# Low-half score matmuls on 64 of the array's 128 rows, neighbouring chunks on different halves

### What does this kernel compute?

```python
def attend(q, K, V, Fq, Fk, q_pos, k_pos):
    ...
        s = jnp.einsum('bqhd,bkhd->bhqk', qblk, K, preferred_element_type=jnp.float32) * scale
        s = s + fblk[..., None] - fkT
        mask = k_pos[None, :] <= pblk[:, None]
        s = jnp.where(mask[None, None], s, -jnp.inf)
        p = jax.nn.softmax(s, axis=-1)
        return jnp.einsum('bqhk,bkhd->bqhd', p.astype(V.dtype), V)
```

### Which lines change?

Keys of even chunks of 512 keep their high part on partitions 0 to 63; those of odd chunks now have it on 64 to 127. The low queries are multiplied by the 64 rows of high keys alone; the product of low queries and low keys is no longer computed. Chunks are scored in twos: first the high-query matmuls of both (with the mask product), then the two low-query matmuls, the first on rows 0 to 63 and the second on rows 64 to 127, into different banks. A tile with one or three chunks has one chunk without a partner.

```diff
@@ split_step
             if kind == KIND_K:
-                high(slot[:, :, 0, :], k_raw[h % 2][:, tiles, :]).then_inc(q_hi, 1)
+                top, low_half = c % 2, 1 - c % 2
+                high(slot[:, :, top, :], k_raw[h % 2][:, tiles, :]).then_inc(q_hi, 1)
                 pool.wait_ge(q_hi, h * 4 + c + 1)
-                pool.tensor_tensor(slot[:, :, 1, :], k_raw[h % 2][:, tiles, :], slot[:, :, 0, :].bitcast(F32),
+                pool.tensor_tensor(slot[:, :, low_half, :], k_raw[h % 2][:, tiles, :], slot[:, :, top, :].bitcast(F32),
                                    ALU.subtract).then_inc(split_done, 1)
@@ score
-            at = h * NQD + q_before(j) + n
-            after(pe, s_taken, at - 2)
-            b, nb = quads(j)[n]
-
-            cols = max(nb, 2) * P
-            keys = ks[h % 2][:, b * P:b * P + cols]
-            out = ps_s[:, at % 3, 0:cols]
-            pe.matmul(out, q_h[:, (4 * h + c) % NQC, j % 4, :], keys, start=True, stop=False)
-            if b + nb == j + 1:
-
-                pe.matmul(ps_s[:, at % 3, (nb - 1) * P:nb * P], ident_b[:, :], mask_b[:, :],
-                          start=False, stop=False)
-            pe.matmul(out, q_l[:, (4 * h + c) % NQC, j % 4, :], keys, start=False, stop=True).then_inc(scored, 1)
+            if n % 2 == 1:
+                return
+            both = range(n, min(n + 2, len(quads(j))))
+            for i in both:
+                at = h * NQD + q_before(j) + i
+                after(pe, s_taken, at - 2)
+                b, nb = quads(j)[i]
+                cols = max(nb, 2) * P
+                pe.matmul(ps_s[:, at % 3, 0:cols], q_h[:, (4 * h + c) % NQC, j % 4, :],
+                          ks[h % 2][:, b * P:b * P + cols], start=True, stop=False)
+                if b + nb == j + 1:
+                    pe.matmul(ps_s[:, at % 3, (nb - 1) * P:nb * P], ident_b[:, :], mask_b[:, :],
+                              start=False, stop=False)
+            for i in both:
+                at = h * NQD + q_before(j) + i
+                b, nb = quads(j)[i]
+                cols = max(nb, 2) * P
+                rows = slice(HD * (i % 2), HD * (i % 2) + HD)
+                pe.matmul(ps_s[:, at % 3, 0:cols], q_l[rows, (4 * h + c) % NQC, j % 4, :],
+                          ks[h % 2][rows, b * P:b * P + cols], start=False, stop=True).then_inc(scored, 1)
```

### What does the profiler show before the change?

The page is one execution under the profiler, slowest core; times in us unless marked ns, Lnnn a source line. Parts: engine busy times, 40 slices in busy tenths (PEclk is TensorE's granted clock), DMA queues, the critical chain, the costliest instruction groups (busy, mean ns, idle before and its releaser), DMA issues.

```text
span 1568.1 us, 24740 instructions
## 1 busy us (share of the span) xinstructions
PE 1514.4 (97%) x9212; PEld 1339.2 (85%) x9212; DVE 892.2 (57%) x2145; ACT 654.6 (42%) x1379; POOL 455.7 (29%) x736
## 2 busy tenths in 40 slices
PE   8999999999999999999999999999998899998999
PEld 8997878878899899998888888888887787777887
DVE  4333112242444423224888988988987788787663
ACT  5443121121211201114977877877876444432220
POOL 2110005555400000113444444444433345322221
PEclk9999999999999999999999999999999999999999
DMA  4533123122100201312233233232323656633442
GB/s 160 154 108 97 49 83 105 47 74 75 56 33 20 71 19 38 75 30 50 50 70 70 52 68 67 54 68 63 54 86 124 206 197 219 236 119 138 161 155 88
DMA packets 177288, 144.65 MB, mean 92 GB/s; under 512 B 103887, under 2 KB 136560, under 8 KB 177168
## 3 DMA queue, kind: packets, MB, share of 16 engines
q1 hardware_dynamic: 174656, 134.08, 29.2%
q10 hardware_dynamic: 2448, 8.91, 1.4%
q0 software_dynamic: 64, 0.07, 0.1%
HBM read 106.50 MB, written 36.53 MB: 91 GB/s over the span
## 4 chain that ended last, share of the span: by engine, by line
PE 70%; DVE 9%; POOL 7%; issue 6%; ACT 4%; DMA 4%; SPq 0%; POOLq 0%; DVEq 0%; ACTq 0%
PE banks L949 18%; PE banks L943 13%; PE banks L2612 8%; PE banks L1581 6%; PE banks L1572 4%; PE banks L1567 3%; POOL in_h_rstd L521 3%; PE banks L1597 3%; PE banks L1598 3%; POOL in_out L526 2%; PE banks L2058 2%; PE banks L1550 2%; PE banks L2039 2%; ACT pa_s_ring L1421 2%; DVE in_out L779 1%
## 5 line engine op out<-in xcount | busy, mean ns | idle before, releaser
L943 PE MATMUL banks<-in_w_hi,in_xt_hi 128*128 128x512 f32 (+1 forms) x680 | 240.7, 354 | 3.6 <-DVE in_w_lo L677 1.8
L943 PE MATMUL banks<-in_w_hi,in_xt_lo 128*128 128x512 f32 (+1 forms) x680 | 238.1, 350 | 0.0
L943 PE MATMUL banks<-in_w_lo,in_xt_hi 128*128 128x512 f32 (+1 forms) x680 | 237.3, 349 | 0.0
L1471 DVE CUSTOM_DVE_ANT_0 pa_s_ring<-banks,pa_f_b 128x512 f32<-128x512 f32 (+2 forms) x320 | 193.1, 603 | 35.6 <-PE banks L1572 32.3
L1519 DVE TENSOR_TENSOR pa_pt_lo<-banks,pa_pt_hi 128x512 fp32r<-128x512 f32 (+2 forms) x320 | 193.0, 606 | 21.0 <-ACT pa_pt_hi L1450 18.4
L949 PE MATMUL banks<-in_xt_hi,in_w_hi 128*128 128x384 f32 (+1 forms) x576 | 194.2, 337 | 5.6 <-DVE in_w_lo L677 5.4
L949 PE MATMUL banks<-in_xt_hi,in_w_lo 128*128 128x384 f32 (+1 forms) x576 | 190.0, 330 | 0.0
L949 PE MATMUL banks<-in_xt_lo,in_w_hi 128*128 128x384 f32 (+1 forms) x576 | 189.6, 329 | 0.0
L1450 ACT ACTIVATE pa_pt_hi<-banks 128x512 fp32r<-128x512 f32 (+2 forms) x320 | 166.6, 534 | 54.1 <-PE banks L1581 53.1
L1581 PE MATMUL banks<-ident,pa_s_ring 128*128 128x128 f32 x1088 | 174.0, 275 | 9.6 <-DVE pa_pt_lo L1519 4.3
L1597 PE MATMUL banks<-pa_pt_hi,pa_vs 128*128 128x256 f32 x576 | 163.6, 300 | 0.4 <-DVE pa_parts L1499 0.3
(11 more groups left out here) (298 smaller groups left out, 2918.4 us busy)
## 6 DMA issues: line engine op xcount, KB each, us to landing
sa_k_c<-in_cache_k_dram SPq DMA_DIRECT2D x8, 2048.0 KB, 9.1
sa_v_c<-in_cache_v_dram SPq DMA_DIRECT2D x8, 2048.0 KB, 8.2
in_w_raw<-in_w_in_dram SPq DMA_DIRECT2D x40, 256.0 KB, 4.0
out_dram<-in_out SPq DMA_DIRECT2D x34, 256.0 KB, 2.0
out_dram<-op_x ACTq DMA_DIRECT2D x17, 512.0 KB, 3.1
op_x<-in_x_prompt_dram SPq DMA_DIRECT2D x16, 512.0 KB, 3.9
in_x<-in_x_prompt_dram SPq DMA_DIRECT2D x14, 512.0 KB, 3.6
pa_f_b<-scratch_f SPq DMA_DIRECT2D x28, 256.0 KB, 5.2
```

Of the source, the lines that this page charges most:

```text
L943: mm = pe.matmul(ps[:, u % NBANK, 0:n], tile_of(xa, t)[:, k, :], wa[:, k, c0:c0 + n], start=(k == 0 and q == 0), stop=(k == KT - 1 and q = ...
L1471: done = dve.tensor_tensor_reduce(scores_of(j)[:, b * P:(b + nb) * P], ps_s[:, (h * NQD + at) % 3, 0:nb * P], f_b[h % 2][:, b * P:(b + nb) ...
```

### How long did it take before?

| | |
|---|---|
| median of 3 runs | 1571.77 us (1565.47 to 1574.16) |
| profiled execution: own time | 1569.85 us |
| profiled execution: span | 1568.1 us |
| TensorE matmul busy | 1514.4 us (97%) |
| VectorE busy | 892.2 us (57%) |
| ScalarE busy | 654.6 us (42%) |
| low-half score matmuls (L1572) | 320, 127.4 us busy |
| high-half score matmuls (L1567) | 320, 138.0 us busy |

### What was predicted before the run?

TensorE was taken to bound prompt attention, busy 497.8 of 515 us. Trips of 58 us less 25 us of overlap gave +33 us, shaded to +26 us on 1572 us: 1598 us, range 1550 to 1626 us.

### Did it help?

The kernel now needs 2.3% more time.

| | before | after |
|---|---|---|
| median | 1569.32 us | 1605.38 us (1603.12 to 1605.89) |
| ratio | | 1.0227, 95% interval 1.0206 to 1.0247 |
| profiled span | 1568.1 us | 1604.1 us |

A forecast was written before the change was run, and what follows sets the result against it.

The forecast's parts named there:

- hoped-for overlap: In prompt attention's scores, 128 pairs of low-half matmuls may run together, saving at best 25 us.
- 0.39 us for a trip: Sample stage: extra time into 16-row matmuls and back to 128 rows; taken as 0.3 us for 192 low-half groups, 58 us.
- one of the two reasons the prediction gave for taking less: Some low-half groups already stand near another change of kind; part of why 0.3 us was taken instead of 0.39 us.
- the second partner's load hides beside the first: In low-half pairs, the second matmul's weight load can hide beside the first; part of why 0.3 us was taken.
- for what the waits hide: Net of pauses and overlap in prompt attention, shaded from +33 us to +26 us.
- scoring in twos: Scoring two chunks at once asks VectorE to free its bank a slot earlier, worth a few microseconds at most.
- The room left to VectorE: In the 515 us of prompt attention VectorE is busy for 418.1 us, leaving some 97 us of room.

### Why the forecast of a slower kernel was right, and where its sum was off

- The main cause is the pause at each change between whole-height (128-row) and half-height (64-row) weights. With chunks in twos over all 128 rows the kernel took 1574.8 us. With 64-row low-half matmuls that all use one half, and so didn't overlap, it took 1624.7 us: 49.9 us for 192 groups of them, 0.26 us for a trip to 64 rows and back. With 96 rows instead of 64, and half of low queries times low keys left out, it took 1575.2 us, so a row count other than 128 has no price of its own; half the height has.
- How the pause works shows in the weight loads. With all rows a load runs some 0.2 us ahead of its matmul, beside the one in flight. At a change it starts with its own matmul: mask to low took 0.160 us where it was 0.039, and after a high-half matmul of 512 columns the step to the low half is 0.326 us where it was 0.229 us. The load behind is late too: the value matmul follows the low-half pair after 0.429 us instead of 0.236 us, and its own second after 0.223 us instead of 0.117 us. The Trainium skill, TensorEngine Tiling (Array Packing), Key Properties, says "Mode switching requires drain". The traces agree in that loads no longer run ahead at a change; whether the array is empty then they can't show, as the ends of matmuls are modelled. Its section Available Configurations has row tilings of 128, 64 and 32 rows; 96 rows behaved here as 128 did (1575.2 and 1574.8 us).
- The hoped-for overlap is real. The prediction allowed at best 25 us for it, and the second matmul of a pair starts 0.003 us after the first. Pairs on two halves took 1605.4 us and pairs on one half 1624.7 us, so it returned 19.3 us. From start to start the low-half matmuls lost 24.3 us (103.2 to 78.9 us in all), as the sum had it; about 5 us of that came back as waits for other engines (TensorE's idle time in the stage rose from 10.6 to 15.6 us). The Trainium skill, TensorE: Matmul & The Clock Gate, Part 3, gives about 4 ns between starts of matmuls on different row groups; the traces agree with 3 ns. The overlap is worth less than the pauses, because it saves the second partner's columns, 0.23 us at most, in 128 pairs, while the pause falls on 192 groups.
- The prediction read 0.39 us for a trip from the 16-row matmuls of another stage and took 0.3 us: 58 us. From start to start the trips cost 62.0 us, 0.32 us each: from a group's first score matmul to the second matmul behind the group, all groups took 247.8 us with pairs on one half and 185.8 us over 128 rows. The reading of 0.39 us holds for a pair on one half without a mask product (0.10 + 0.10 + 0.09 + 0.11 = 0.40 us: high to low, low to low, low to value, value to value, each against 128 rows). With a mask product it is 0.12 + 0.02 + 0.09 + 0.11 = 0.34 us, since behind that product a load is late at 128 rows as well. That was one of the two reasons the prediction gave for taking less. The other, that the second partner's load hides beside the first, holds only for pairs on two halves, and there the step behind the pair grows from 0.323 to 0.429 us.
- The prediction took 7 us off "for what the waits hide", and that was right. Trips less overlap are 62.0 - 24.1 = 37.9 us from start to start (24.1 us is the overlap by whole groups), but 1605.4 - 1574.8 = 30.6 us in the kernel's time: 7.3 us hidden. TensorE's idle time in the stage fell by 6.5 us between these two kernels, from 22.1 to 15.6 us.
- The terms that were mis-sized are scoring in twos and, less, the trips. The prediction called scoring in twos "worth a few microseconds at most" and left it out of its sum; over all rows it took 1574.8 us against 1569.7 us, 5.1 us more (2 to 6 us by its interval). Its reason was also another: TensorE waited 0.4 us for a bank of scores, but 8.7 us instead of 4.3 us for VectorE's split of turned probabilities and 4.3 us instead of 2.1 us for GpSimd's split. Term by term, the forecast was 58 - 25 - 7 + 0 = 26 us, and the runs give 62.0 - 24.1 - 7.3 + 5.1 = 35.7 us. That this equals the measured difference (1605.4 less 1569.7 us) is no check of it, since the hidden part is what is left over between the kernels' times. The first timing of the change gave 36.1 us. The forecast was 1598 us, 1605.4 us were measured, inside its range of 1550 to 1626 us.
- The room left to VectorE was judged rightly in its size: it does the same work in the stage, 418.1 us before and 417.7 us after. But room on average didn't keep TensorE from waiting for it when chunks are scored in twos.
- Two rivals are out. If scoring in twos were the main cause, 64-row matmuls in the old order would have cost nothing, but they took 1666.7 us. If only two streams at once were slow, a lone 64-row matmul would be free, but 320 lone ones cost 97 us.

### What carries over to other kernels?

Count the changes between whole-height and part-height matmuls before you count the columns that packing saves. Here a trip to 64 rows and back cost 0.26 us of the kernel's time and an overlapped pair of up to 512 columns gave back 0.15 us (19.3 us for 128), so packing of this kind pays only where many part-height matmuls stand in a row: by these two numbers a trip would want two overlapped pairs or more, an estimate that no run here tried. Matmuls over 96 rows cost no trip here, but two of them don't fit side by side into 128 rows.

When you split a forecast into terms, measure them both from start to start and in the kernel's time. The pauses came to 62.0 us by the first and 49.9 us by the second.

### What did the runs show of the hardware that I had not expected?

A trip doesn't become cheaper right behind the float32 transposes, although it does behind a mask product (0.34 us instead of 0.40 us for a pair on one half, from start to start). With the low halves moved right behind the float32 transposes the kernel took 1610.3 us, not the 1577 us I had expected: the step into the low half then takes 0.202 us, where the high half had followed the transposes after 0.028 us, and the step out of it is still 0.428 us. The late load between transposes and the high-half matmul and the pause of a change of height thus don't merge. Why they don't stays open. Also, a pause in a nearly full engine isn't all lost: when the 64 lone trips were taken out, their groups became 19.7 us shorter from start to start (0.31 us for each), but the kernel only 12.2 us, 0.19 us for each.
